# Hybrid attention layer on 8 cores: query tiles 2 to 5 indexed two tiles ahead with TensorE sums, and part of the index relus of tiles 8 to 15 on VectorE

## What was changed

It has three parts, with the buffers and semaphores that they need. (1) Tiles 2 to 5 get their index scores two tiles ahead: tiles 1 and 2 during tile 0, tile 3 during tile 1, and so on. VectorE searches tile i+2 while tile i runs, with a score buffer for even and one for odd tiles; projections and casts of the inputs move ahead with it. (2) In tiles 2 to 5 TensorE sums the heads, and ScalarE copies the sums out. (3) In tiles 8 to 15, from the third chunk of 512 keys on, the second of a chunk's two relus is done by VectorE instead of ScalarE (36 relus in all).

```diff
-SUMS_FROM = 6
+SUMS_FROM = 2
+EARLY_TO = 5
...
-OPENING += [("cmpo", 1, 0, 0)] + [("qT", 0, w, LAST) for w in range(2)] + [p for p in FRONT[0][1] if p[0] == "z"]
+OPENING += front_pieces(2)[0] + [("cmpo", 1, 0, 0)] + [("qT", 0, w, LAST) for w in range(2)] + [p for p in FRONT[0][1] if p[0] == "z"] + [("qiT", 2, 0, LAST)]
...
-    if nxt_:
-        for ch_ in range(nchunks(i_ + 1)):
+    for j_ in ((1, 2) if i_ == 0 else (i_ + 2,) if i_ + 2 <= EARLY_TO else () if i_ + 1 <= EARLY_TO or not nxt_ else (i_ + 1,)):
+        for ch_ in range(nchunks(j_)):
...
+RELU_APART_FROM = 8
+def relu_apart(t):
+    return TURNS[t][0] == "idx" and TURNS[t][1] >= RELU_APART_FROM and TURNS[t][2] >= 2 and TURNS[t][3] == 1
...
+            SC_early = [SC[:, k * 1536:k * 1536 + 1536] for k in range(2)]
+            RR_high = [SC[:, 3072 + k * 512:3584 + k * 512].bitcast(BF16).rearrange("p (a b) -> p a b", b=512) for k in range(2)]
...
+        def scores_read(e, t):
+            if relu_apart(t):
+                e.wait_ge(v_relu, V_READS[t + 1])
+            else:
+                e.wait_ge(a_exp, t + 1 - V_READS[t + 1])
...
+            def read_sums(t):
+                for j, ch in SUM_AT.get(t, ()):
+                    if j > EARLY_TO:
+                        continue
+                    w = min(512, nkeys(j) - ch * 512)
+                    e.wait_ge(p_sum, SUM[j, ch] + 1)
+                    if j >= 4:
+                        e.wait_ge(v_negd, j - 2)
+                    act(SC_early[j % 2][:, ch * 512:ch * 512 + w], FF[:, ch % 2, 0:w], AF.Copy).then_inc(a_S, 1)
...
+                if j >= RELU_APART_FROM:
+                    for ch in range(nchunks(j)):
+                        t = TURN[j, ch, 1]
+                        if relu_apart(t):
+                            w = min(512, n - ch * 512)
+                            e.wait_ge(p_sc, t + 1)
+                            relu_room_free(e, j, PAIR[j, ch, 1])
+                            ts(relu_room(j, PAIR[j, ch, 1])[:, :, 0:w], PP[t % 2][:, :, 0:w], 0.0, None, ALU.max).then_inc(v_relu, 1)
+                        if ch >= 1:
+                            take_sums(ch - 1)
+                    take_sums(nchunks(j) - 1)
+                    return
...
-            for i in range(NQ):
-                if i >= 2:
-                    residual(i - 2)
+            select(0, big)
+            for i in range(EARLY_TO - 1):
+                j = i + 2
                 if i >= 1:
                     global_factors(i - 1)
+                    local_factors(i)
+                index_scores(j)
+                if i == 0:
+                    local_factors(i)
+                bracket(j)
+                for it in range(NIT):
+                    search_pass(j, it)
+                    if j + 1 <= EARLY_TO and it == 8:
+                        gates(j + 1)
+                if i >= 1:
+                    residual(i - 1)
+                select(i + 1, big)
+                mask_keys(j)
```

More of the change, by code:

```diff
@@ L129 @@
     at_ = d0
-    if nxt_:
-        for ch_ in range(nchunks(i_ + 1)):
+    for j_ in ((1, 2) if i_ == 0 else (i_ + 2,) if i_ + 2 <= EARLY_TO else () if i_ + 1 <= EARLY_TO or not nxt_ else (i_ + 1,)):
+        for ch_ in range(nchunks(j_)):
             at_ = d0 + 1 + ch_ if ch_ < 2 or i_ >= SELECT_LATE_FROM else d0 + 4 + ch_
-            if i_ + 1 >= SUMS_FROM:
+            if j_ > EARLY_TO:
                 at_ = d0 - 1 if ch_ == 0 else d0 + 1 + (ch_ - 1) // 2
@@ L136 @@
             if i_ == 0:
-                at_ = 0
-            RELUS.setdefault(at_, []).extend((i_ + 1, ch_, pair) for pair in range(2))
+                at_ = 0 if j_ == 1 else 2
+            RELUS.setdefault(at_, []).extend((j_, ch_, pair) for pair in range(2))
     if i_ >= SELECT_LATE_FROM:
@@ L142 @@
         put(d0 - 1 if i_ == 0 else d0 + max(0, min(7, n_ - 3)) if i_ < 5 else min(at_ + 1, s0 - 3), "nsT", i_, 0, LAST)
-    at_ = min(max(at_ + 1, d0 + 1), last_) if i_ else 1
+    at_ = min(max(at_ + 1, d0 + 1), last_) if i_ else 2
     end_ = END["win", i_ + 1] - 2 if nxt_ else FIRST["sel", i_] + 8
@@ L149 @@
         a_, b_ = front_pieces(i_ + 2)
+        ahead_ = i_ + 3 <= EARLY_TO
+        if i_ + 2 <= EARLY_TO:
+            a_ = []
+            if ahead_:
+                b_[2 * (LAST + 1):2 * (LAST + 1)] = front_pieces(i_ + 3)[0]
         if i_ >= MIX_APART:
@@ L153 @@
             a_.insert(0, ("mxT", i_ - 1, 0, LAST))
-        second_ += a_ + b_ + [("qiT", i_ + 2, 0, LAST)]
+        second_ += a_ + b_
+        if ahead_:
+            second_.append(("qiT", i_ + 3, 0, LAST))
+        elif i_ + 2 > EARLY_TO:
+            second_.append(("qiT", i_ + 2, 0, LAST))
     elif i_ >= 1:
@@ L187 @@
     TURNS.append(("step", s_))
+RELU_APART_FROM = 8
+def relu_apart(t):
+    return TURNS[t][0] == "idx" and TURNS[t][1] >= RELU_APART_FROM and TURNS[t][2] >= 2 and TURNS[t][3] == 1
+V_READS = [0]
+for t_ in range(len(TURNS)):
+    V_READS.append(V_READS[-1] + relu_apart(t_))
 SUM_AT = {}
@@ L193 @@
     if turn_[0] == "idx" and turn_[1] >= SUMS_FROM and turn_[3] == 1:
-        SUM_AT.setdefault(max(t_ + 1, TURN[FIRST["dsa", turn_[1] - 1]]), []).append(turn_[1:3])
+        SUM_AT.setdefault(max(t_ + 1, TURN[2]) if turn_[1] <= EARLY_TO else max(t_ + 1, TURN[FIRST["dsa", turn_[1] - 1]]), []).append(turn_[1:3])
         SUM[turn_[1:3]] = len(SUM)
@@ L247 @@
 number_jobs()
+EARLY_SUMS = sum(nchunks(j_) for j_ in range(SUMS_FROM, EARLY_TO + 1))
 READ = {}
@@ L328, in build @@
         RSx = sbuf(es, "RSx", [128, 3, NQ])
-        G = [sbuf(es, "G%d" % k, [128, 24]) for k in range(3)]
+        G = [sbuf(es, "G%d" % k, [128, 24]) for k in range(4)]
         wi = [sbuf(es, "wi%d" % k, [128, 4]) for k in range(2)]
@@ L443, in search_room @@
         def search_room(j):
-            return (SC1, gm_1, gm2_1, junk1) if j == 1 else (SC, gm, gm2, junk8)
+            if j == 1:
+                return SC1, gm_1, gm2_1, junk1
+            return SC_early[j % 2] if j <= EARLY_TO else SC, gm, gm2, junk8
         def relu_room(j, m):
-            return RR1[m] if j == 1 else RR[m % 4]
+            if j == 1:
+                return RR1[m]
+            if j <= EARLY_TO and m % 4 >= 2:
+                return RR_high[m % 4 - 2]
+            return RR[m % 4]
         def hT_of(j):
+            if j in (2, 4, 6):
+                return xh[:, 0:1024].rearrange("p (a b) -> p a b", b=128)
             return hT_1 if j == 1 else hT_b
@@ L487, in build @@
         v_F = sem("v_F")
+        a_S = sem("a_S")
         p_pv = sem("p_pv")
@@ L505, in build @@
         a_exp = sem("a_exp")
+        v_relu = sem("v_relu")
         a_ev = sem("a_ev")
@@ L536, in build @@
         g_rs1 = sem("g_rs1")
+        g_gc = sem("g_gc")
         v_qs1 = sem("v_qs1")
@@ L598, in query_done, with relu_room_free @@
                 e.wait_ge(g_qr, normed(j) + w + 1)
+        def scores_read(e, t):
[3 more added lines that the diff above has]
+                e.wait_ge(a_exp, t + 1 - V_READS[t + 1])
+        def relu_room_free(e, j, m):
+            if j > EARLY_TO and m % 4 >= 2:
+                e.wait_ge(v_negd, j - 1)
+            if m >= 4 and PAIRS[m - 4][0] >= SUMS_FROM:
+                e.wait_ge(p_sum, SUM[PAIRS[m - 4][0:2]] + 1)
         def sums_done(e, j):
-            if j >= SUMS_FROM:
-                e.wait_ge(v_F, SUM[j, nchunks(j) - 1] + 1)
+            if j > EARLY_TO:
+                e.wait_ge(v_F, SUM[j, nchunks(j) - 1] + 1 - EARLY_SUMS)
+            elif j >= SUMS_FROM:
+                e.wait_ge(a_S, SUM[j, nchunks(j) - 1] + 1)
             else:
@@ L641, in load_cs2 @@
                 if j >= 2:
-                    e.wait_ge(g_qr, normed(j))
+                    e.wait_ge(g_gc, j - 1)
                     e.wait_ge(d_cs2, 16 * (j - 1))
@@ L705, in _ @@
             load_cs2(2)
+            load_x2(3)
             e.wait_ge(p_hid, 4)
@@ L709, in _ @@
             load_residual(0)
+            load_cs2(3)
             for i in range(NQ):
@@ L715, in _ @@
                     load_masks(i + 1)
-                if i + 3 < NQ:
+                if i + 4 <= EARLY_TO + 1:
+                    load_x2(i + 4)
+                elif EARLY_TO + 1 < i + 3 < NQ:
                     load_x2(i + 3)
-                if i + 3 < NQ:
+                if 1 <= i and i + 3 < NQ:
                     load_cs2(i + 3)
@@ L863, in bank_free @@
                     if before[0] == "sum":
-                        e.wait_ge(v_F, SUM[before[1:]] + 1)
+                        if before[1] <= EARLY_TO:
+                            e.wait_ge(a_S, SUM[before[1:]] + 1)
+                        else:
+                            e.wait_ge(v_F, SUM[before[1:]] + 1 - EARLY_SUMS)
                     elif before[0] == "out":
@@ L901, in index_products @@
                 if t >= 2:
-                    e.wait_ge(a_exp, t - 1)
+                    scores_read(e, t - 2)
                 else:
@@ L916, in sum_heads @@
                 for pair in range(2):
```

(110 more changed lines are left out.)

## The program it belongs to

```python
logits = jnp.einsum('bthd,bsd->bths', qi_b, ki) * (IDX_DIM ** -0.5)          # 4 index heads
score = jnp.einsum('bths,bth->bts', jax.nn.relu(logits), wi_b).astype(jnp.float32)
score = jnp.where(key_pos[None, None, :] <= t[None, :, None], score, NEG)
_, idx = lax.top_k(score, topk)                                              # topk = 256
k_sel = k[b_ix, idx]
v_sel = v[b_ix, idx]
...
o_nsa = o_nsa.reshape(B, S, NSA_WIDTH) * jax.nn.silu(z_n)
o_dsa = o_dsa.reshape(B, S, DSA_WIDTH) * jax.nn.silu(z_d)
mixed = jnp.concatenate([o_nsa, o_dsa], axis=-1)
return x + jnp.einsum('bsc,cd->bsd', mixed, w_out)
```

## Baseline

| | |
|---|---|
| time, median of 3 runs | 1378.21 us (1377.26 to 1379.08) |
| the profiled execution | 1379.09 us, span of its slowest core 1377.6 us |
| busy: PE, DVE, ACT, POOL | 1168.3, 1011.9, 1066.6, 653.6 us |
| chain that ended last | PE 45%, DVE 24%, ACT 14%, issue 11% |
| mean granted TensorE clock, slowest core | 0.952 |

### One profiled run, no edit

How to read it: one execution, slowest core, us unless ns; L and a number is a source line. 1 busy time by engine, 2 the same in 40 slices (tenths; PEclk the granted TensorE clock), 3 DMA queues, 4 the chain that set the end, 5 groups by cost and what they waited for, 6 DMA issues and landing times.

```text
span 1377.6 us, 35441 instructions; the slowest of 8 cores (1370.1 to 1377.6 us)
## 1 busy us (share of the span) xinstructions
PE 1168.3 (85%) x10856; PEld 604.5 (44%) x10856; DVE 1011.9 (73%) x1700; ACT 1066.6 (77%) x1386; POOL 653.6 (47%) x851
## 2 busy tenths in 40 slices
PE   4989977767777778888898988989989899898896
PEld 2666646323333334343444443434434444345453
DVE  3889956547878888797878696977959869779501
ACT  4777734556765768887888888898888989889786
POOL 1677775287658467483645361806327045020200
PEclk9999988769988989999999999999999999999899
DMA  8885553130110110101010101010010100100000
GB/s 260 186 214 181 168 119 74 34 65 18 52 52 3 51 36 2 52 19 35 19 35 19 35 4 49 2 52 2 19 35 1 52 2 1 35 2 2 31 17 32
DMA packets 32864, 71.24 MB, mean 52 GB/s; under 512 B 6320, under 2 KB 15536, under 8 KB 32560
## 3 DMA queue, kind: packets, MB, share of 16 engines
q1 hardware_dynamic: 30960, 62.69, 14.9%
q0 software_dynamic: 1728, 6.29, 3.0%
HBM read 66.87 MB, written 8.39 MB: 55 GB/s over the span
## 4 chain that ended last, share of the span: by engine, by line
PE 45%; DVE 24%; ACT 14%; issue 11%; DMA 3%; POOL 2%; DVEq 1%; SPq 1%; ACTq 0%; POOLq 0%
PE p_pp L730 24%; PE p_ff L730 12%; DVE s_junk L1501 10%; PE p_oo L730 7%; ACT s_ET L1080 6%; ACT s_RR L1080 3%; DVE s_thr L1302 2%; DVE s_kbufa L1297 2%; DMA s_wst<-wQ 1%; ACT s_junk L1080 1%; DMA s_xta<-x_all 1%; DVE s_SC L1305 1%; PE p_ff L733 1%; DVE s_hTa L1345 1%; DVE s_junk L1475 1%
## 5 line engine op out<-in xcount | busy, mean ns | idle before, releaser
L1080 ACT ACTIVATE s_ET<-p_pp 128x1024 bf16<-128x1024 f32 x644 | 643.3, 1027 | 123.9 <-PE p_pp L730 109.9
L1501 DVE TENSOR_SCALAR_CACHE_REDUCE s_junk<-s_SC,s_thr 128x768 uint8<-128x768 f32 (+13 forms) x154 | 421.4, 2736 | 16.4 <-DVE s_thr L1302 0.2
L730 PEld LDWEIGHTS p_oo<-s_Vaug,s_ET 128*128 128x128 bf16 x4960 | 230.5, 99 | 170.4 <-issue 55.1
L730 PE MATMUL p_oo<-s_Vaug,s_ET 128*128 128x65 bf16 x4960 | 258.8, 196 | 15.6 <-ACT s_OcmpA L1080 9.7
L1774 POOL TENSOR_TENSOR s_OselA<-s_OselA,s_cfB 128x512 f32<-128x512 f32 x15 | 15.8, 1054 | 379.6 <-DVE s_SC L1444 275.7
L730 PE MATMUL p_pp<-s_QMT,s_KT 128*128 128x512 bf16 x544 | 164.5, 384 | 26.0 <-ACT s_ET L1080 15.7
L730 PE MATMUL p_ff<-s_wQb,s_xhb 128*128 128x512 bf16 (+1 forms) x600 | 156.3, 373 | 21.7 <-ACT s_mixT L1080 13.8
L730 PE MATMUL p_pp<-s_i,s_negd 128*128 128x512 bf16 x540 | 167.9, 393 | 0.0
L730 PE MATMUL p_pp<-s_QdT,s_KT 64*128 64x512 bf16 x544 | 108.6, 394 | 16.0 <-DVE s_negd L1302 9.2
L1302 DVE TENSOR_SCALAR s_thr<-s_thr,s_widths 128x1 f32<-128x1 f32 x330 | 80.3, 243 | 36.2 <-DVE s_thr L1302 0.9
L1444 DVE COPY s_SC<-p_ff 128x512 f32<-128x512 f32 (+1 forms) x60 | 39.5, 668 | 78.9 <-PE p_ff L730 78.5
(11 more groups left out here) (226 smaller groups left out, 2017.6 us busy)
## 6 DMA issues: line engine op xcount, KB each, us to landing
s_xta<-x_all SPq DMA_DIRECT2D x32, 512.0 KB, 5.6
s_wst<-wQ SPq DMA_DIRECT2D x32, 291.5 KB, 4.2
s_xr<-x_own SPq DMA_DIRECT2D x16, 512.0 KB, 4.0
s_xt<-xT_own SPq DMA_DIRECT2D x15, 512.0 KB, 3.9
y<-s_xr SPq DMA_DIRECT2D x15, 512.0 KB, 2.8
s_csa<-cs_all SPq DMA_DIRECT2D x32, 64.0 KB, 2.8
s_w1b<-w POOLq DMA_DIRECT2D x4, 512.0 KB, 9.3
s_wKb<-w POOLq DMA_DIRECT2D x4, 512.0 KB, 13.2
```

The costliest lines, as they stand in the source:

```text
L730: return e.matmul(out, lhsT=lhsT, rhs=rhs, start=start, stop=stop, skip_group_check=True)
L1080: return e.activation(out=out, in_=in_, func=func, **kw)
L1501: e.tensor_scalar(out=junk8[:, 0:n], in0=SC[:, 0:n], scalar1=thr[:, 0:1], scalar2=None, op0=ALU.is_ge, op1=ALU.add, accum_out=thr[:, 1:2]) ...
```

## Forecast, written ahead of the run

The prediction took the threshold search before the next mask as the early bound and ScalarE as the late one. From 1378 us it took 15 us early and 10 us late, giving 1353 us, between 1336 and 1371 us.

## On the chip

New time over old: 1.0106, so slower.

| | before | after |
|---|---|---|
| time, median | 1378.31 us (5 runs) | 1393.95 us (5 runs) |
| ratio of the runs, 95% interval | | 1.0106 (1.0093 to 1.0120) |
| span of the profiled execution's slowest core | 1377.6 us | 1390.2 us |
| spans of the eight cores | 1370.1 to 1377.6 us | 1383.1 to 1390.2 us |
| granted clock of the eight cores | 0.952 to 0.963 | 0.958 to 0.966 |

The kernel is slower by 1.1%, on every core, at granted clocks in the same range as before. One run of after at 1442 us, with the clock of one die at 0.88, stands in the median but is left out of the ratio, by which the kernel is 14.6 us slower and not 15.6.

A forecast was written before the change was run, and what follows sets the result against it.

The forecast's parts named there:

- late ScalarE is the limit: Late index stage: four relus and an exp take 5.0 us of ScalarE's 5.37 us per two chunks.
- with two relus fewer TensorE becomes the limit at 4.7 us: Late index stage: ScalarE then needs about 3 us; about 0.35 us saved per chunk over 36 chunks, 12 us.
- VectorE waits for sums there anyway: Late index stage: VectorE, busy only 3.5 of 15 us, can take two of the four relus.
- a little is lost where it is still in its selection: Late index stage: VectorE may still be selecting when its first relu comes due; 12 us saved is counted as 10.
- The strongest way to the other side: Late, VectorE and TensorE stall 1.2 us at 36 relus; early, GpSimd shrinks the gain; near 1392 us, chance of slower 0.08.
- in the early tiles the search that the next mask waits for is the limit: Tiles 1 to 4, 280 to 503 us: starting searches earlier and moving head sums takes roughly 25 us off VectorE's path.
- TensorE, freed of it, reaches 86% busy: Tiles 1 to 4: (167 + 10)/0.86 gives 206 us instead of 223, 17 us less, counted as 15.
- GpSimd's load: Tiles 1 to 4: GpSimd, busy 157 of 223 us, prepares queries further ahead, keeping TensorE below later tiles' 90%.

The follow-up runs named there:

- the early part alone: Changed kernel with all relus back on ScalarE, leaving tiles 2 to 5 indexed two tiles ahead with sums by TensorE: 1381.29 us, ratio 1.0013 against the kernel before.

## Looking back

### Why the prediction was wrong

The forecast was 1353 us, 25 us faster; measured were 1393.95 us, 15.6 us slower by the medians. The main cause of the slowdown is the part of the index relus that VectorE took over in tiles 8 to 15: put alone into the kernel before, those 36 relus made it 10.8 us slower (ratio 1.0079, 1.0064 to 1.0094), while the early part alone left it within 1 to 2 us (1.0013, 1.0001 to 1.0025).

**The prediction said that late ScalarE is the limit, at 5.0 of 5.37 us per two chunks, and that with two relus fewer TensorE becomes the limit at 4.7 us; gain 10 us.** This is the step that failed. Call the work of two chunks of 512 keys, from one exp of ScalarE to the next, a round. An engine that was busy 89% of a stage looked like its limit, and the next limit was taken to be TensorE's busy time. But in the trace TensorE and ScalarE were each busy 4.7 us of the 5.37 (the 5.0 us add up single reads whose records overlap), and the round was a chain: TensorE fills one of two score buffers, a reader empties it, and TensorE, in its fixed order, then goes on. Before the change the chain ran through three ScalarE reads in a row (2.86 us) and 2.24 us of TensorE. With the 36 relus on VectorE it ran through one VectorE relu (1.24 us) and 3.92 us of TensorE. ScalarE was then busy 3.0 us of a round instead of 4.7, and the round went from 5.37 to 5.48 us. With TensorE sending the next scores before the head sums it was 5.56 us with the relus on VectorE and 5.56 us without. The Trainium skill, "PSUM — Partial Sum Buffer", section "Engine vs sequencer instructions", says that the queues of ScalarE, VectorE and GpSimd are strict FIFO and that matmuls start and complete in program order; the traces agree, since nothing behind the late relu on VectorE or behind TensorE's 0.99 us wait for it went ahead.

**It said that VectorE waits for sums there anyway, and that a little is lost where it is still in its selection.** The mechanism was seen and mis-sized. VectorE was idle later in the stage, but in every one of the eight tiles its first relu fell due while it was still at the selection of key blocks for the tile's selected branch, and at a copy behind that, and TensorE waited 0.65 to 0.99 us for it. With the relus only from the fifth chunk on (20 instead of 36), where VectorE had idled 1.6 to 2.0 us before the first, the kernel lost 3.3 us instead of 10.8, and on five of eight cores the tiles concerned took only 1.0 us more, against 11.2 us with all 36. From the lengths of the stages, an estimate: a relu by itself costs about 0.09 us, and the early ones some 0.6 us a tile. A VectorE relu of 128x1024 out of PSUM, the memory that TensorE writes its results to, took 1.22 us against 1.02 us on ScalarE. The Trainium skill, "VectorE: DVE Perf Modes", section "Why PSUM operands drop a tier", says that VectorE has one read port on PSUM and runs single-precision operands from there at 1x; the trace fits it: the mask operation `s_negd`, with 1024 elements from SBUF, took 0.75 us.

**The strongest way to the other side that the prediction named** was TensorE waiting for relus in VectorE's program order and an early gain shrunk by GpSimd, with 1392 us. The direction and both places are what happened, and it had too small a chance. That its number came so near the measured one is luck: 1.2 us at each of 36 relus was far too much for the late part (measured 0.3 us a relu), and the early part gained nothing rather than a few us.

**It said that in the early tiles the search that the next mask waits for is the limit, and that TensorE, freed of it, reaches 86% busy; gain 15 us.** The search was freed as planned. VectorE's work between 280 and 503 us fell from 173 to 131 us, and the mask of tile 2 was ready 36 us before it was used, where before the tile's first score followed it at once. But TensorE stayed at 166 of 223 us, as before, because in place of the mask it waited three times, 21 us in all, for an index query that GpSimd made only after a query norm of 11.5 us. GpSimd's load had been named, at 157 of 223 us, but as a cause of 4% less, not as a new chain. With the index query put before that norm and all relus on ScalarE, the kernel took 1372.5 us, 8.8 us less than the early part alone and 7.4 us less than the kernel before (ratio 0.9950, 0.9935 to 0.9964). So the early idea has a gain, about half of the 15 us forecast. The 15 us came from busy shares, and TensorE's idle time for masks was smaller: in the kernel before it stood idle for a mask 9.2 us in all between 255 and 510 us. Its waits for ScalarE's read-out of the gate projections, 8.0 us from 255 to 400 us with the index query first, were there before too, with 10.0 us.

What stays open: about 3 of the 11.2 us that the late part costs in tiles 7 to 14 lie outside the index stages on the core that was read, and no run tells them apart. Why three cores lost up to 3.5 us with 20 relus and the other five 1.0 us isn't shown either. No kernel was run that starts VectorE's selection earlier.

### What to carry to other kernels

A busy share near 90% doesn't make an engine the limit of a stage in which two buffers are handed back and forth: follow one round from an instruction to its next occurrence, and see which links remain when the busy engine gets lighter, and which other ring is then the longest. A read-out moved to another engine must be asked for two things, how long it takes there and what stands before it in that engine's order at the moment when it first falls due; the idle time later in the stage doesn't pay for that first wait. And when work is moved further ahead, every engine that prepares it has to be ordered for the new deadline, not for the old one.

### What was not expected of the hardware's behaviour here

Sending two matmul groups in the other order (the next scores before the head sums of 0.97 us) made the kernel before, otherwise unchanged, 13 us slower (1.0101, 1.0085 to 1.0118), although no engine got more work: the index stages of tiles 7 to 14 grew from 181.5 to 195.4 us. The longer round (5.56 against 5.37 us, 26 rounds) makes up about 5 of these 14 us by an estimate; where the rest lies isn't shown. And a shift of two reads of five from ScalarE to VectorE left that round at 5.56 us to within the resolution of the trace.
